# Residual and gate folded into the accumulated totals of an MoE layer, its last expert finished by column half

**Trace summary.** The page is one execution under the profiler, slowest core; times in us unless marked ns, Lnnn a source line. Parts: engine busy times, 40 slices in busy tenths (PEclk is TensorE's granted clock), DMA queues, the critical chain, the costliest instruction groups (busy, mean ns, idle before and its releaser), DMA issues.

```text
span 1115.0 us, 19017 instructions
## 1 busy us (share of the span) xinstructions
PE 1005.7 (90%) x8006; PEld 660.0 (59%) x8006; DVE 319.9 (29%) x856; ACT 142.3 (13%) x285; POOL 12.5 (1%) x18
## 2 busy tenths in 40 slices
PE   5998889999999999999999998989899898999895
PEld 2767438666565656565656565655556565656562
DVE  1578845212121212121212121312212222213133
ACT  2102653000100010001000100010000100010002
POOL 0020000000000000000000000000000000000000
PEclk9899997999999999999999999999999999999999
DMA  9999962999999999999999999999999999999993
GB/s 375 403 418 410 427 196 86 420 421 426 427 427 427 427 427 429 427 430 429 427 429 427 430 426 431 427 430 428 428 429 427 430 428 429 428 430 429 427 429 143
DMA packets 38726, 450.03 MB, mean 404 GB/s; under 512 B 5494, under 2 KB 7848, under 8 KB 9416
## 3 DMA queue, kind: packets, MB, share of 16 engines
q1 hardware_dynamic: 38096, 447.56, 95.3%
q10 hardware_dynamic: 456, 1.52, 0.6%
q0 software_dynamic: 144, 0.52, 0.1%
HBM read 448.52 MB, written 1.07 MB: 403 GB/s over the span
## 4 chain that ended last, share of the span: by engine, by line
PE 63%; DMA 27%; DVE 5%; ACT 3%; issue 1%; SPq 0%; POOLq 0%; POOL 0%; DVEq 0%; ACTq 0%
PE bank L1079 28%; DMA ring<-w_experts 24%; PE bank L1144 15%; PE bank L1054 5%; PE bank L844 4%; PE bank L1046 3%; DMA ring<-w_head 2%; PE bank L1132 1%; ACT late L486 1%; PE bank L896 1%; DVE late L745 1%; DVE late L743 1%; PE bank L1075 1%; DVE ring L525 1%; DMA late<-b_gate_up 1%
## 5 line engine op out<-in xcount | busy, mean ns | idle before, releaser
L1079 PE MATMUL bank<-ring,late 128*64 128x256 f32 x4096 | 469.8, 380 | 17.4 <-DMA ring<-w_experts 17.3
L1079 PEld LDWEIGHTS bank<-ring,late 128*64 128x64 f32 x4096 | 286.9, 137 | 164.6 <-DMA ring<-w_experts 20.2
L1144 PE MATMUL bank<-ring,late 128*64 128x256 f32 x2048 | 229.8, 381 | 22.0 <-ACT late L486 22.0
L1144 PEld LDWEIGHTS bank<-ring,late 128*64 128x64 f32 x2048 | 143.5, 137 | 101.3 <-ACT late L486 29.6
L755 DVE COPY late<-bank 64x512 f32<-64x512 f32 x32 | 21.9, 683 | 244.1 <-PE bank L1144 244.1
L743 DVE TENSOR_SCALAR late<-bank 128x256 f32<-128x256 f32 x64 | 27.2, 425 | 200.9 <-PE bank L1079 200.9
L736 DVE TENSOR_SCALAR late<-bank 128x512 f32<-128x512 f32 x32 | 22.1, 692 | 216.9 <-PE bank L1079 216.9
L1046 PEld LDWEIGHTS bank<-late,xn_rows 128*128 128x128 f32 x544 | 63.4, 195 | 7.2 <-issue 6.2
L1046 PE MATMUL bank<-late,xn_rows 128*128 128x128 f32 x544 | 66.6, 282 | 0.9 <-DVE late L700 0.9
L1054 PE MATMUL bank<-late 128*128 128x512 f32 x128 | 59.5, 606 | 3.5 <-issue 3.5
L480 ACT ACTIVATE late<-late 128x512 f32<-128x512 f32 x32 | 20.2, 631 | 305.6 <-DVE late L736 305.6
(11 more groups left out here) (158 smaller groups left out, 466.3 us busy)
## 6 DMA issues: line engine op xcount, KB each, us to landing
ring<-w_experts SPq DMA_DIRECT2D x192, 2048.0 KB, 31.0
ring<-w_head SPq DMA_DIRECT2D x36, 1024.0 KB, 19.1
late<-bias_lines SPq DMA_DIRECT2D x1, 2048.0 KB, 31.3
x_rows<-x SPq DMA_DIRECT2D x2, 512.0 KB, 4.5
gates<-b_ada_row SPq DMA_DIRECT2D x2, 512.0 KB, 18.0
ring<-w_kv SPq DMA_DIRECT2D x2, 512.0 KB, 17.3
out<-xn_rows SPq DMA_DIRECT2D x2, 512.0 KB, 2.6
late<-b_gate_up ACTq DMA_DIRECT2D x3, 256.0 KB, 7.5
```

The costliest lines, as they stand in the source:

```text
L1079: last = pe.matmul(to[half * SLOTS:(half + 1) * SLOTS, c * QW:(c + 1) * QW], xT_e[:, e // 2 % 2, k, odd * SLOTS:(odd + 1) * SLOTS], ring[: ...
L1144: last = pe.matmul(Y[rows * SLOTS:(rows + 1) * SLOTS, c * QW:(c + 1) * QW], actT[:, blk * P + part * SLOTS:blk * P + (part + 1) * SLOTS], ...
```

**Timings so far.**

| | before |
|---|---|
| runs, us | 1119.92, 1116.56, 1120.95 (median 1119.92) |
| profiled execution, us | 1116.69 |
| its span, us | 1115.0 |
| busy PE / DVE / ACT / POOL, us | 1005.7 / 319.9 / 142.3 / 12.5 |
| DMA over the span | 450.03 MB, 404 GB/s |
| granted TensorE clock, mean | 0.986 |

**Task.**

```python
logits = t @ w_router + b_router
top_val, top_idx = lax.top_k(logits, 4)
combine = sum(one_hot(top_idx, 32) * softmax(top_val)[..., None], axis=1)
for e in range(32):
    gu = t @ w_gate_up[e] + b_gate_up[e]            # 1024 -> 2048
    g, u = min(gu[:, :1024], 7.0), clip(gu[:, 1024:], -7.0, 7.0)
    y = ((u + 1) * (g * sigmoid(1.702 * g))) @ w_down[e] + b_down[e]
    out = out + combine[:, e:e + 1] * y
x = x1 + gate_f * out
return rmsnorm(x, g_final)
```

**Change tried.** The totals begin with gate times b_down (b_down is multiplied by the gate in bdown_sb) and with x_rows, which identity matmuls add. VectorE alone takes each expert's result from Y and multiplies it by the gate on the way; ScalarE's copy goes. The banks of totals now stand for contiguous column halves, so a scatter has eight matmuls of 256 columns instead of four of 512. The loop is cut in passes 0 to 4, then the load of the count and the branch to further rounds (not taken here), then passes 5 and 6 in a second loop, and the last pass as code of its own. In it, the last expert's two down chunks are loaded in halves, the first column half is scattered in the middle of the second one's products, and the closing norm reads the totals in the banks. The store goes in four pieces instead of two.

```diff
+TURN = 5
+LAST = ITERS - 1
...
         def all_rounds(eng, body, begin=0):
 
-            with nc.Fori(begin, ITERS, engines=[eng.engine], hint_back_edge=True) as p:
+            with nc.Fori(begin, TURN, engines=[eng.engine], hint_back_edge=True) as p:
                 body(p, p)
             eng.wait_ge(routed, 1)
-            busiest = eng.value_load(peak[0:1, 0:1], min_val=1, max_val=S)
-            with eng.If(busiest > SLOTS):
-                with eng.Fori(1, (busiest + (SLOTS - 1)) // SLOTS) as r:
-                    with eng.Fori(0, ITERS) as p:
+            spill = eng.value_load(peak[0:1, 0:1], min_val=0, max_val=S - 1)
+            with eng.If(spill >= SLOTS):
+                with eng.Fori(0, spill // SLOTS) as r:
+                    with eng.Fori(TURN, ITERS) as p:
                         body(r * ITERS + p, p)
-            return (busiest + (SLOTS - 1)) // SLOTS * ITERS
+                    with eng.Fori(0, TURN) as p:
+                        body(r * ITERS + (ITERS + p), p)
+            with nc.Fori(TURN, LAST, engines=[eng.engine], hint_back_edge=True) as p:
+                body(spill // SLOTS * ITERS + p, p)
+            body(spill // SLOTS * ITERS + LAST, LAST, closing=True)
+            return spill // SLOTS * ITERS + ITERS
...
-            def load_experts(it, p):
+            def load_experts(it, p, closing=False):
                 for e in range(EPB):
                     for j in range(CPE):
                         n = PRE + CPE * e + j
                         sp.wait_ge(half_used, it * (2 * EPB * CPE) + (2 * (n - RING) + 2))
+                        if closing and e == EPB - 1 and j >= 4:
+
+                            for hf in range(2):
+                                sp.dma_start(ring[:, n % RING, hf * HT:(hf + 1) * HT].rearrange("p k n -> p (k n)"),
+                                             w_experts[bass.ds((p * EPB + e) * CPE + j, 1), :,
+                                                       hf * HT * CW:(hf + 1) * HT * CW].rearrange("a p n -> p (a n)")
+                                             ).then_inc(half_in[n % RING][hf], 16)
+                            continue
                         sp.dma_start(ring[:, n % RING].rearrange("p k n -> p (k n)"),
                                      w_experts[bass.ds((p * EPB + e) * CPE + j, 1)].rearrange("a p n -> p (a n)")
                                      ).then_inc(half_in[n % RING][0], 16)
 
             all_rounds(sp, load_experts)
-            for t in range(TT):
-                sp.wait_ge(fin_ready, t + 1)
-                sp.dma_start(out[t * P:(t + 1) * P, :], xn_rows[:, t, :]).then_inc(result_out, 16)
-            sp.wait_ge(result_out, 16 * TT)
+            for n, (t, c) in enumerate(((0, 0), (0, 1), (1, 1), (1, 0))):
+                sp.wait_ge(*((fin_ready, n + 1) if n < 3 else (fin_act, 1)))
+                sp.dma_start(out[t * P:(t + 1) * P, c * CW:(c + 1) * CW], xn_rows[:, t, c * CW:(c + 1) * CW]
+                             ).then_inc(result_out, 16)
+            sp.wait_ge(result_out, 2 * 16 * TT)
...
-                    wait_experts(a, it, e, 6)
-
-                    if not odd:
-                        a.wait_ge(scattered, it * 2 + (u + 1))
-                    a.activation(y_rows[SLOTS:P, 1 - odd, :], Y[SLOTS:P, :], ACT.Copy).then_inc(y_ready, 1)
-
             all_rounds(a, experts)
-            rms_rows(lambda n, half, t: (x2_ready if half else x2_half_ready, t + 1), X2_ORDER, 2, 2 * TT)
+
+            a.activation(stat[:, 15:16], eps, ACT.Sqrt)
+
+            def squares_of(t, c):
+                a.wait_ge(moe_done, TT * c + t + 1)
+                a.activation(xn_rows[:, t, c * CW:(c + 1) * CW], bank[2 * t + c][:, :], ACT.Square,
+                             accum_out=stat[:, 16 + 2 * t + c:17 + 2 * t + c]).then_inc(squares, 1)
+
+            def root_of(t):
+                a.wait_ge(means, t + 1)
+                a.activation(stat[:, 10 + t:11 + t], stat[:, 8 + t:9 + t], ACT.Sqrt, bias=eps, scale=1.0 / D
+                             ).then_inc(roots, 1)
+
+            squares_of(0, 0)
+            squares_of(1, 0)
+            squares_of(0, 1)
+            root_of(0)
+            squares_of(1, 1)
+            root_of(1)
+            a.wait_ge(row_scale, TT)
+            a.wait_ge(first_columns, TT)
+            a.activation(xn_rows[:, 1, 0:CW], last_rows[:, 1, :], ACT.Identity, scale=stat[:, 13:14]).then_inc(fin_act, 1)
...
+            def take_y(odd, frm, c0, c1):
+
+                for low in range(2):
+                    half = odd ^ low ^ 1
+                    rows = slice((1 - low) * SLOTS, (2 - low) * SLOTS)
+                    gate_f = gates[rows, 1, :].rearrange("p (c h n) -> p h c n", c=2, h=2)[:, half, c0:c1]
+                    last = v.tensor_tensor(y_rows[rows, half, c0 * QW:c1 * QW].rearrange("p (c n) -> p c n", n=QW),
+                                           frm[rows, :].rearrange("p (c n) -> p c n", n=QW), gate_f, ALU.mult)
+                last.then_inc(y_ready, 1)
...
+                    if closing and e == EPB - 1:
+                        wait_experts(v, it, e, 5)
+                        take_y(odd, Y[:, 0:QW], 0, 1)
+                        wait_experts(v, it, e, 6)
+                        take_y(odd, T[:, 0:QW], 1, 2)
+                        continue
                     wait_experts(v, it, e, 6)
                     if not odd:
                         v.wait_ge(scattered, it * 2 + (u + 1))
-                    v.tensor_copy(y_rows[0:SLOTS, odd, :], Y[0:SLOTS, :]).then_inc(y_low_ready, 1)
+                    take_y(odd, Y[:, :], 0, 2)
...
+            v.tensor_tensor(bdown_sb, bdown_sb, gates[0:NE, 1, :], ALU.mult).then_inc(bdown_ready, 1)
             all_rounds(v, experts)
 
             v.wait_ge(gfin_in, 16)
-            for n, (half, t) in enumerate(X2_ORDER):
-                v.wait_ge(moe_done, n + 1)
-                x2, xg, gt = (a.rearrange("p (c h n) -> p h c n", c=2, h=2)[:, half]
-                              for a in (x_rows[:, t, :], xn_rows[:, t, :], gates[:, 1, :]))
-                gated = v.tensor_tensor(xg, bank[2 * t + half][:, :].rearrange("p (c n) -> p c n", c=2), gt, ALU.mult)
-                if half == 0:
-                    gated.then_inc(moe_gated, 1)
-                else:
-                    link(gated)
-                    v.tensor_tensor(x2, x2, xg, ALU.add).then_inc(x2_ready, 1)
-            for t in range(TT):
+
+            def mean_of(t):
+                v.wait_ge(squares, 4 * TT + t + 1)
+                v.tensor_tensor(stat[:, 8 + t:9 + t], stat[:, 16 + 2 * t:17 + 2 * t], stat[:, 17 + 2 * t:18 + 2 * t],
+                                ALU.add).then_inc(means, 1)
+
+            def scale_of(t):
                 v.wait_ge(roots, 2 + TT + t)
-                link(v.reciprocal(stat[:, 12 + t:13 + t], stat[:, 10 + t:11 + t]))
-                v.scalar_tensor_tensor(xn_rows[:, t, :], x_rows[:, t, :], stat[:, 12 + t:13 + t], gfin,
-                                       ALU.mult, ALU.mult).then_inc(fin_ready, 1)
+                v.reciprocal(stat[:, 12 + t:13 + t], stat[:, 10 + t:11 + t]).then_inc(row_scale, 1)
+                v.wait_ge(row_scale, t + 1)
+
+            def last_columns(t):
+                v.scalar_tensor_tensor(xn_rows[:, t, CW:D], bank[2 * t + 1][:, :], stat[:, 12 + t:13 + t],
+                                       gfin[:, CW:D], ALU.mult, ALU.mult).then_inc(fin_ready, 1)
+
+            for t in range(TT):
+                v.wait_ge(squares, 3 * TT + t + 1)
+                v.tensor_tensor(last_rows[:, t, :], bank[2 * t][:, :], gfin[:, 0:CW], ALU.mult).then_inc(first_columns, 1)
+            mean_of(0)
+            scale_of(0)
+            v.wait_ge(first_columns, 1)
+            v.tensor_scalar(xn_rows[:, 0, 0:CW], last_rows[:, 0, :], stat[:, 12:13], None, ALU.mult).then_inc(fin_ready, 1)
+            last_columns(0)
+            mean_of(1)
+            scale_of(1)
+            last_columns(1)
...
-            def scatter(stop):
-                for t in range(TT):
-                    for half in range(2):
-                        last = pe.matmul(total[t][half][:, :], gT[:, t, half, :], y_rows[:, half, :],
-                                         start=False, stop=stop)
+            def scatter(columns, stop):
+                for c in columns:
+                    for t in range(TT):
+                        for half in range(2):
+                            last = pe.matmul(total[t][c][:, half * QW:(half + 1) * QW], gT[:, t, half, :],
+                                             y_rows[:, half, c * QW:(c + 1) * QW],
+                                             start=False, stop=(stop and half == 1))
                         if stop:
...
                 pe.wait_ge(combT_ready, 1)
-                pe.wait_ge(bdown_in, 16)
+                pe.wait_ge(bdown_ready, 1)
                 pe.wait_ge(routed, 1)
                 for t in range(TT):
                     for c in range(2):
```

(89 more changed lines are left out.)

**Outcome.** Change in run time: +0.49%.

The changed kernel takes 1124.86 us (median of ten runs, 1122.21 to 1126.93) beside 1120.24 us for the kernel before (ten runs, 1116.56 to 1122.88): the ratio is 1.0049, 95% interval 1.0034 to 1.0064, or 5.5 us more on 1120. The profiled execution took 1124.90 us, with a span of 1123.2. The profiled execution of before was one of its shortest, so the two spans lie 8.2 us apart, not 5.5; the traces say where, the medians how much.

What follows compares the result with a forecast made beforehand. TensorE and weight stream were taken as almost balanced, TensorE's chain counting at the end. Additions in the loop were absorbed; the tail ended 3.7 us sooner, span near 1111.3, giving 1116.0 us on the median, range 1112.0 to 1120.5.

Steps and rivals of the forecast that it cites:

- The tail: Last product to span end: 15.3 us before; after, products end near 1101.5, span near 1111.3, 3.7 us sooner.
- two terms that were set to nothing: Identity matmuls, some 4 us, and load of the count with branch, 2.77 us: both taken up by waits for chunks.
- once and early, where the later waits for chunks absorb them: Identity matmuls at the start of the totals: some 4 us of TensorE, hidden by later waits for chunks.
- the 2.8 us read at the end of the loop of before: Idle before the last scatter, 2.77 us, taken as the load of the count and branch, moving between passes five and six.
- Absorption: Behind passes five and six, remaining waits for chunks, 6.5 us, take up the load of the count and the branch.
- three eighths of the 17.3 us of waits, 6.5 us: Share of TensorE's waits for chunks between 200 and 1100 us said to lie behind the load and branch.
- The slower case that the prediction named: TensorE's late-loop additions exceed remaining waits: some 8 us against a gain of 4, 1124 us; slower by over 0.5%: 0.12.
- the bubble between passes: Late in the loop, one of TensorE's additions in the slower case; together some 8 us, running through to the end.
- more weight loads in each scatter: In each scatter late in the loop, another TensorE addition in the slower case; together some 8 us.

**Why the prediction was wrong.**

It said 1116.0 us, 0.35% faster, with a range of 1112.0 to 1120.5. The kernel takes 1124.86 us and is 0.49% slower (0.34 to 0.64%). The tail, from the first down product of the last expert to the end, became shorter as forecast; two terms that were set to nothing, and one that was missing, cost more than it brought. Below, "all three out" is the changed kernel without the identity matmuls, without the turn (the load of the count and the branch between passes five and six) and with the last pass in the loop. Lateness is how much later than in the kernel before the same expert's activation is transposed; experts count from 0 to 31, and expert 2 is the first behind the start of the totals.

**Main cause: the four identity matmuls that add x1 at the start of the totals.** Their own cost was right, some 4 us forecast and 4.6 measured. The step that failed was "once and early, where the later waits for chunks absorb them". Without them the kernel is faster by 5.5 us (ratio 1.0035 with, 0.9986 without, last pass as code of its own in both) or by 6.2 us (1.0032 with, 0.9977 without, turn in both), each difference uncertain by about 2 us; of the 6.2 us, 4.7 lie before the last instruction.

The trace shows how. From 170 to 190 us the weight stream stands (DMA share 0.01), its eight slots full, and a slot is refilled only when TensorE is done with it. So at first the stream lives on the slots that TensorE gives back: in the kernel before, a chunk of 2 MB, 4.9 us of transfer at 428 GB/s, landed 10.6 us after its issue near 200 us, which is about two refills under way, and 16.9 us after it near 250 us. From about 650 us on it was 33 us, nearly all the slots. The start of the totals grew from 3.7 to 8.3 us: four more matmuls, and a stationary operand that alternates between them. While it runs, and the scatter behind it, no slot comes free. The refills under way ran out, and the DMA share fell to 0.80 in 256 to 268 us and 0.97 in the next 12, which is 4.1 us of transfer; in both kernels without the identity matmuls whose clock stayed high there, it was 1.01 and 1.02. The stream doesn't get such time back: from about 280 us to the end it runs near 428 GB/s in both kernels, and from about 650 us on it sets TensorE's pace. The waits of TensorE for chunks (17.3 us before, all but 1.0 us of them behind 640 us) are slack of TensorE against the stream and can't hide a loss of the stream itself. The lateness of 4.0 us at expert 2 is 5.0 us at expert 16, and without the identity matmuls it is -0.2.

The place decides, as far as the traces go. With the same matmuls moved between passes five and six they ran inside a stop of TensorE, and the lateness rose there by 5.6 us, as it does without them. That kernel took 1121.87 us beside 1118.56 before (ratio 1.0025), 2.7 us better with an uncertainty of 2.2. In its profiled execution the low clock struck near 250 us and cost TensorE 3.3 us, and a hole in the stream followed again. With all three out the low clock cost 1.7 us there, the stream lost 1.7 us, and 1.9 us of lateness were left at the end. How much the move gains where the clock stays high isn't shown.

**The last pass as code of its own: 4.0 us with nothing else of the three, 1.9 us beside the others.** The first figure is uncertain by 2.6 us. This term wasn't in the forecast. In the changed kernel's trace VectorE waited 5.8 us for nothing visible in the middle of the last pass, TensorE stood 4.1 us for it where it always stands 1.0, the granted clock fell to 0.50, and the 64 down products behind took 10.07 us instead of 7.1: the lateness rose from 6.7 us at expert 29 to 12.4 at 31, the last, and nothing was left behind it to make it good. With the last pass in the loop it is 7.6 us from expert 24 to the last. With only this pass as its own code TensorE itself stopped for 4.6 us, shortly behind the entry. Fetches of instructions fit these stops: 26 with all three out, 35 with this pass alone, 37 with the turn alone, 49 in the changed kernel. One of 8 KB falls in 1069.0 to 1071.5 us, the stretch of VectorE's stop, one of 16 KB in 984 to 991 us in the kernel with only this pass, the stretch of TensorE's stop. But in the changed kernel one of 16 KB falls in 990 to 992 us, and TensorE stood only 1.5 us there. By the Trainium skill (Runtime: NRT & Kernel Launch, Instruction fetch mechanics) a taken branch to a page that isn't loaded makes the engine wait for the fetch. The 6.0 us that TensorE waited behind the turn, which has a branch over the further rounds, agree. That page also calls the cost of running straight on over a page's border "mostly hidden"; the last pass runs straight on, so if its stops are such borders, the 4.6 us of TensorE and the 3.1 us by which VectorE's stop held up its next operation show that here it wasn't. No run separates the fetch from the rest of such a stop, so the fetch as its cause isn't shown.

**The turn between passes five and six: 3.0 us alone (uncertain by 2.5), 1.6 us beside the others, forecast 0.** The stop was 6.0 us and not the 2.8 us read at the end of the loop of before, and the half clock behind it added to it. Absorption was right in kind: of 5.6 us of lateness at the turn, four experts later 1.5 were left, and without the turn the lateness stayed flat at 5.1 us. The sizes were wrong: three eighths of the 17.3 us of waits, 6.5 us, were set against a stop of 2.8 us, but the waits aren't spread evenly over the passes. Behind 752 us there were 12.8 us of them, and even so 1.5 us of a stop twice as long were left. Each of these two terms, taken beside the others, is no larger than its own uncertainty of about 2.3 us.

**The tail was right.** From the first down product of the last expert to the end of the span it is 18.5 us instead of 22.65, a gain of 4.2 where 3.7 was forecast, and the last product ended 9.2 us after the first began, as computed. But the finish by column half wins little: with both halves scattered after the products it is 18.8 us. Most of the gain comes with the folded gate and residual, and with the load of the count that no longer stands before the last scatter; no run parts the two. With all three out the kernel runs at 0.9950 of before.

Along one path the ratios are 0.9950 with all three out, 0.9986 with the last pass as its own code, 1.0035 with the identity matmuls too, 1.0049 with the turn too, the changed kernel. The largest step is that of the identity matmuls. The slower case that the prediction named had TensorE's additions running through to the end at 1124 us, close to the time, but by luck: it named the bubble between passes and more weight loads in each scatter, late in the loop, and not the hole in the stream. Scatters of twice as many weight loads took as long as before (3.6 to 3.7 us).

**What to carry to other kernels.**

Slack of the compute engine against a stream hides compute work only while the stream stays fed. Right after a restart with a full ring the stream has only the few slots that the engine has given back; a few microseconds in which none comes free let it run dry, and here that was never made good. So read the DMA share in the windows just behind the place where the work goes. Code that runs once late in a kernel, an unrolled last pass or a branch, can cost a stop of some 5 to 6 us on an engine, as it did here, and then a stretch at the low clock, and a gain of half a microsecond in the tail doesn't pay for it. Judge a change of many parts by its parts: here the folding of the gate and the norm from the totals, without the identity matmuls that the result needs, was worth 5.6 us.

**What the runs showed of the hardware that wasn't expected.**

- The low clock after a stop: TensorE stood 4.1 us in the last pass, 3.1 more than usual, and the 64 products behind took 10.07 us instead of 7.1, nearly as much again. By the Trainium skill (TensorE: Matmul & The Clock Gate, Part 1: The HAM clock gate) the two levels are 1.2 and 2.4 GHz; the granted 0.50 and 1.00 of the rows agree.
- The low clock came without a stop, too. In the kernel with x1 moved it fell near 250 us, where TensorE ran 4.2 us of matmuls over 32 of 128 partitions and then the scatter (0.80 over 240 to 256 us), in the kernel with all three out it was 0.89 over the same stretch, and in the other two kernels with the same instructions there it was 1.00.
- The twelve executions of the kernel with x1 moved ran from 1117.84 us at a mean granted clock of 0.985 to 1125.13 us at 0.977.
- With the turn and the identity matmuls kept and the last pass in the loop, six of eight executions ran 5.0 to 5.3 us beyond their last instruction, where nearly all others of these kernels ran 1.7 to 2.0. It was seen only by setting each execution's time beside its span, and its cause is open.
